# Six probability buffers in an attention's pipeline, and an adaLN row product on two column groups of the array

## The chip, the cores and the metric

The kernel runs on one core of a Trainium2 chip. The metric is the device time of one execution in microseconds (us), the median of several runs. A profiled execution of the same program gives a trace of every instruction on the five engines: TensorE (PE, with its weight loads as PEld), VectorE (DVE), ScalarE (ACT), GpSimd (POOL) and SyncE (SP), which issues most of the transfers.

## What is computed

One step of a two-layer backbone for 128 context tokens and 512 latent tokens (five tiles of 128, t = 0 the context). Two pieces of it matter here. The first is the adaLN modulation of layer 0, half 0, for the two conditioning vectors `c_ctx` and `c`:

```python
def adaln(cvec, w, b):
    return jnp.split(jax.nn.silu(cvec) @ w + b, 6, axis=-1)      # w: (1024, 6144) float32
sh1, sc1, g1, ... = adaln(...)
h = rmsnorm(x, norm1_g) * (1.0 + sc1) + sh1
```

The second is the attention of layer 1: grouped-query attention of 8 heads of 64 on 2 key heads, once over all keys (C) and once over a window with a sink (D):

```python
s = jnp.einsum('bqhgd,bshd->bhgqs', qi, k) * scale
p = jax.nn.softmax(s, axis=-1)                # D: a per-head sink logit stands in the sum too
o = jnp.einsum('bhgqs,bshd->bqhgd', p, v)
```

All data is float32.

## The kernel before

The program is a row of stages with a barrier between them: setup, the first modulation (`modulation`), the projection, the recurrence and the output of the even layer, its expert mixer (`peer`), then the odd layer's projection (`odd_front`), its attention (`attention`), `mix_and_modulate`, a second `peer` and the final norm. Inside a stage each engine has an instruction list written out in the code, and semaphores hold the lists together: an engine works through its list in order and stands at the first instruction whose semaphore has not come.

`modulation`, the first working stage. The weights for the 3072 columns of shift, scale and gate come in six pieces of 512 columns (2 MB each) into a ring of two slots. The first two pieces are loaded by the setup stage; piece n is loaded by SP when the products of piece n-2 are complete (`rows_full`, L413). For each piece TensorE multiplies eight 128-row slices of the weights with the two conditioning vectors (L435: stationary 128x2, moving 128x512) and accumulates them in partitions 0 and 1 of one PSUM bank. The trace shows each float32 product as two matmul records, so 16 for a piece. VectorE adds the bias (L487), and TensorE then spreads the two rows of the piece before over all 128 partitions (`wide`, L425), which VectorE copies to their places (L478, L481). When all six are there, the five tiles of `x` are normalized and modulated (L497, L499) and turned.

`attention`. There are 80 units (t, C or D, head), in 40 pairs. A unit at t = 0 has one key block; C at t > 0 has five blocks (640 keys), D has three at t = 1 and t = 4 and four at t = 2 and 3. A unit goes through these steps:

- scores, TensorE (`scores`, L2221 the local keys, L2228 the cached ones), into one of two PSUM places, by the parity of the unit. The scores of a pair wait until the exponentials of the pair before are done (`exp_ready`), or, for D at t > 0, until its maxima are (`max_ready`), since D's scores are copied out with a mask.
- maximum, VectorE (`maximum`: mask L2297, maximum L2301, sign and scale L2303 or L2306).
- exponential with its sum, ScalarE (`exps`, L2349; for D also the sink's, L2352), into a probability buffer.
- reciprocal of the sum, VectorE (`invert`, L2317 for D, L2318).
- multiplication of the probabilities with it, GpSimd (L2274).
- turning the blocks, TensorE (`turn`, L2237), into one PSUM place; it waits for GpSimd (`normed`) and for the evacuation of the unit before (`probsT_used`).
- evacuation of the turned blocks, ScalarE (`evacuate`, L2362).
- product with the values, TensorE (`weigh`, L2253), for a set of eight units in two parts, whose two key heads go to partitions 0 to 63 and 64 to 127 of a bank; VectorE copies it out (`output`, L2328).

Per pair p TensorE's list has: turn unit 2p-4, scores of pair p, turn unit 2p-3, and in two of four pairs a part of `weigh`. ScalarE's has: evacuate 2p-4, exponential 2p, evacuate 2p-3, exponential 2p+1. VectorE's has: maximum 2p, reciprocal 2p-2, maximum 2p+1, reciprocal 2p-1, and in one of four pairs `output`. Each unit's probability buffer is one of four.

SP issues in this stage 40 copies of 1 MB from memory to memory for the next `peer`, with no wait between them.

Of the kernel before, what the change touches and what calls it, by code (L numbers as in the profile page):

```python
# [15 lines left out]
ALU = mybir.AluOpType  # L16
# [370 lines left out]
def modulation(nc, s, m, a, l, half, early):  # L387

    D, KD, T = s.D, s.KD, s.T
    NCH = 3 * D // 512  # L390
    per_row = D // 512
    ring = two_slots(m, s, (0, KD * 512))
    first_landed = list(m.early.n)
# [10 lines left out]
    with phase(nc, "w_landed*2 bias_landed gain_landed rows_full row_ready wide_full wide_used chain_a chain_v "  # L404
# [11 lines left out]
        @block.tensor  # L416
        def _(pe):
            def wide(n):

                pe.wait_ge(S.row_ready, n + 1)  # L420
                for st in range(2):
                    i = 2 * n + st
                    if i >= 4:
                        pe.wait_ge(S.wide_used, i - 3)
                    pe.matmul(m.ps[:, 2 + i % 4, :], m.pick[:, st, :], rows[:, n * 512:(n + 1) * 512],  # L425
                              start=True, stop=True).then_inc(S.wide_full, 1)

            for n in range(NCH):
                if n < 2:
                    pe.wait_ge(m.early.sems[n], 16 * first_landed[n])  # L430
                else:
                    pe.wait_ge(S.w_landed[n % 2], 16 * (n // 2))
                    pe.wait_ge(S.row_ready, n - 1)
                for k in range(KD):
                    mm = pe.matmul(m.ps[0:2, n % 2, :], m.cT[:, k, :], ring[n % 2][:, k, :],  # L435
                                   start=(k == 0), stop=(k == KD - 1))
                mm.then_inc(S.rows_full, 1)
                if n >= 1:
                    wide(n - 1)
# [27 lines left out]
        def _(dve):  # L467
# [16 lines left out]
            dve.wait_ge(S.gain_landed, 16)  # L484
            for n in range(NCH):
                dve.wait_ge(S.rows_full, n + 1)
                dve.tensor_tensor(rows[:, n * 512:(n + 1) * 512], m.ps[0:2, n % 2, :],  # L487
                                  bias[:, n * 512:(n + 1) * 512], ALU.add).then_inc(S.row_ready, 1)
                if n >= 1:
                    widened(n - 1)  # L490
            widened(NCH - 1)
# [1655 lines left out]
def attention(nc, s, m, a, j, l, early):  # L2147
# [7 lines left out]
    v = odd_views(s, m)  # L2155
    hd = v.hd
    SCALE = hd ** -0.5
    GROUP = 4
    window = m.arena[:, 0:512].rearrange("p (c n) -> p c n", c=4)
    probs = m.arena[:, 512:3072].rearrange("p (b n) -> p b n", b=4)  # L2160
    turned_words = T * GROUP * P
    probsT = [words.rearrange("p (c h n) -> p c h n", c=T, h=GROUP) for words in (
        m.arena[:, 3072:3072 + turned_words], m.arena[:, 3072 + turned_words:3072 + 2 * turned_words],
        m.h[:, 1:5].rearrange("p t d -> p (t d)")[:, 0:turned_words])]
    assert 3072 + 2 * turned_words <= QKV_AT and turned_words <= 4 * s.D
    masked = m.h[:, 0, :].rearrange("p (b n) -> p b n", b=2)
    sink, neg_sink = m.small[:, 0:8], m.small[:, 8:16]
    big, neg, total, own, inv = (m.small[:, 16 + 4 * i:20 + 4 * i] for i in range(5))
# [30 lines left out]
    with phase(nc, "small_landed signs scores_full chain_v max_ready exp_ready inv_ready normed probsT_full probsT_used "  # L2199
# [9 lines left out]
        def _(pe):  # L2209
# [21 lines left out]
            def turn(i):  # L2231
                t, kind, h = units[i]
                pe.wait_ge(S.normed, i + 1)
                if i >= 1:
                    pe.wait_ge(S.probsT_used, i)
                for c in range(len(blocks(t, kind))):
                    mm = pe.transpose(m.ps[:, 4 + c // 4, (c % 4) * P:(c % 4 + 1) * P],  # L2237
                                      probs[:, i % 4, c * P:(c + 1) * P], m.ident[:])
                mm.then_inc(S.probsT_full, 1)

            def weigh(g, part):
# [26 lines left out]

        @block.gpsimd
        def _(pool):  # L2270
            for i, (t, kind, _) in enumerate(units):
                n, k = len(blocks(t, kind)) * P, i % 4
                pool.wait_ge(S.inv_ready, i + 1)
                pool.tensor_tensor(probs[:, k, 0:n], probs[:, k, 0:n], inv[:, k:k + 1].to_broadcast([P, n]),  # L2274
                                   ALU.mult).then_inc(S.normed, 1)

        @block.vector
        def _(dve):
# [5 lines left out]
            def maximum(i):  # L2284

                t, kind, h = units[i]
                n, k = len(blocks(t, kind)) * P, i % 4
# [21 lines left out]
            def invert(i):  # L2309

                _, kind, _ = units[i]
                k = i % 4
                if i >= 4:
                    dve.wait_ge(S.normed, i - 3)
                dve.wait_ge(S.exp_ready, i + 1)
                if kind == "D":
                    c(dve.tensor_tensor(total[:, k:k + 1], total[:, k:k + 1], own[:, k:k + 1], ALU.add))  # L2317
# [22 lines left out]
        @block.scalar  # L2340
        def _(act):
            def exps(i):
                t, kind, h = units[i]
                n, k = len(blocks(t, kind)) * P, i % 4
                act.wait_ge(S.max_ready, i + 1)
                if i >= 4:
                    act.wait_ge(S.probsT_full, i - 3)
                src = masked[:, i % 2, 0:n] if kind == "D" and t > 0 else scores_at(i, n)
                e = nc.scalar.activation(probs[:, k, 0:n], src, ACT.Exp, scale=SCALE, bias=neg[:, k:k + 1],  # L2349
                                         accum_out=total[:, k:k + 1])  # L2350
                if kind == "D":
                    e = nc.scalar.activation(own[:, k:k + 1], neg[:, k:k + 1], ACT.Exp, bias=sink[:, h:h + 1])  # L2352
# [12 lines left out]
            for pair in range(PAIRS + 2):  # L2365
                for i in (2 * pair, 2 * pair + 1):
                    if i >= 4 and i % 2 == 0:
                        evacuate(i - 4)
                    if i < U and i % 2 == 0:
                        exps(i)  # L2370
                    if i >= 4 and i % 2 == 1:
                        evacuate(i - 4)
                    if i < U and i % 2 == 1:
                        exps(i)


# [74 lines left out]
```

## Time and profile before

| | |
|---|---|
| median of 3 runs | 4606.71 us (4606.09 to 4613.48) |
| profiled execution, its own time | 4603.73 us |
| its span, first to last instruction | 4601.9 us |
| the modulation, first product to first turn | 16.8 to 76.3 us of the span |
| the attention, first scores to the next stage | 2583.5 to 2795.9 us of the span |
| mean granted TensorE clock | 0.951 |

The span is read with the busy shares beside it: TensorE is busy for nine tenths of it, mostly in the two `peer` stages, which the change does not touch. So what the change is worth has to be read inside the two stages above.

### The profile page before, as it was taken

The page shows a single profiled execution, that of the slowest core. Times are in us where ns is not written, and L with a number is a line of the kernel's source. Part 1 is how long each engine was busy: PE and PEld are TensorE (multiplying, and loading weights), DVE is VectorE, ACT ScalarE, POOL GpSimd, SP SyncE. Part 2 cuts the span into 40 slices and gives each one's busy share as a digit, 9 for nine tenths or more (in the row PEclk, how much of TensorE's full clock was granted, in tenths as well). Part 3 has the DMA queues.
Part 4 walks back from the last instruction along what each step waited for, and adds up shares of the span by engine and source line. Part 5 has one row for each costly group of instructions (what it writes and reads, how often), then busy time and mean ns, then how long its engine had stood idle before and what let it go on. Part 6 is the DMA issues. An engine that isn't in the chain of part 4 may idle for free. (4 is left out here: it accounts for less than half of the span.)

```text
span 4601.9 us, 42282 instructions
## 1 busy us (share of the span) xinstructions
PE 4165.8 (91%) x14022; PEld 2358.7 (51%) x14022; DVE 3175.1 (69%) x6012; ACT 938.6 (20%) x2042; POOL 1365.3 (30%) x1267
## 2 busy tenths in 40 slices
PE   7997779898999999999997678989999999999997
PEld 2556757555656554444443344755565564444443
DVE  3885755899888875655653454689888886655655
ACT  1212212102535330000002352210253451000000
POOL 0003600243111344545421240024211144544542
PEclk9998889999999999999998789999999999999998
DMA  6875854697767899999979573569776699999995
GB/s 203 273 248 160 274 167 83 208 318 273 256 223 251 304 371 390 387 391 383 391 272 310 175 214 96 126 215 330 257 251 222 237 351 373 392 386 389 386 390 216
DMA packets 613063, 1281.93 MB, mean 279 GB/s; under 512 B 41784, under 2 KB 356280, under 8 KB 606574
## 3 DMA queue, kind: packets, MB, share of 16 engines
q1 hardware_dynamic: 405944, 627.91, 41.2%
q0 software_dynamic: 147456, 536.94, 32.6%
q10 hardware_dynamic: 59448, 114.40, 6.6%
q8 instruction: 113, 1.85, 0.2%
q14 instruction: 102, 0.84, 0.1%
HBM read 1174.96 MB, written 238.36 MB: 307 GB/s over the span
## 5 line engine op out<-in xcount | busy, mean ns | idle before, releaser
L1511 PE MATMUL ps<-hT,arena 128*128 128x384 f32 x4096 | 1379.3, 496 | 89.4 <-DVE arena L1754 89.0
L1511 PEld LDWEIGHTS ps<-hT,arena 128*128 128x128 f32 x4096 | 783.7, 194 | 632.4 <-DVE arena L1754 92.1
L1451 POOL DMA_INDIRECT arena<-in_peer_v,small x512 | 551.7, 1078 | 1410.4 <-DVE mod_shift L1781 1318.6
L1447 POOL DMA_INDIRECT arena<-in_peer_u,small x512 | 590.6, 1154 | 778.5 <-DVE tail L1763 449.5
L1558 PE MATMUL ps<-arena 128*128 128x512 f32 x1536 | 693.4, 613 | 85.2 <-DMA arena<-in_peer_v 85.2
L1558 PE MATMUL ps<-arena,mod_scale 128*128 128x512 f32 x1536 | 664.4, 593 | 0.0
L1781 DVE SCALAR_TENSOR_TENSOR mod_shift<-arena,tail,mod_shift 128x1024 f32<-128x1024 f32 x508 | 651.4, 1282 | 12.2 <-DVE h L1726 1.0
L1763 DVE CUSTOM_DVE_ANT_0 arena<-arena,h 128x1024 f32<-128x1024 f32 x512 | 617.0, 1214 | 16.8 <-DMA arena<-in_peer_u,small 13.1
L1558 PEld LDWEIGHTS ps<-arena 128*128 128x128 f32 x1536 | 300.5, 197 | 476.4 <-issue 474.5
L1558 PEld LDWEIGHTS ps<-arena,mod_scale 128*128 128x128 f32 x1536 | 292.5, 190 | 366.7 <-issue 366.0
L1788 DVE TENSOR_TENSOR arena<-arena 128x384 f32<-128x384 f32 x128 | 71.2, 556 | 535.0 <-DMA arena<-act_rows 535.0
L1754 DVE STREAM_TRANSPOSE arena<-arena 128x1024 f32<-128x1024 f32 x256 | 317.7, 1241 | 171.3 <-PE ps L1511 170.4
L1587 ACT ACTIVATE arena<-ps 128x384 f32<-128x384 f32 x256 | 125.5, 490 | 971.3 <-PE ps L1511 971.3
L1490 PE MATMUL ps<-hT,arena 128*128 128x256 f32 (+1 forms) x1024 | 287.3, 435 | 2.4 <-DMA arena<-in_peer_w_q 2.4
L1627 ACT ACTIVATE tail<-tail 128x8 f32<-128x8 f32 x64 | 13.3, 208 | 1330.0 <-DVE tail L1763 1325.5
L1606 ACT ACTIVATE arena<-arena,h 128x128 f32<-128x128 f32 x768 | 234.9, 388 | 38.7 <-ACT arena L1587 38.7
L1490 PEld LDWEIGHTS ps<-hT,arena 128*128 128x128 f32 x1024 | 191.2, 192 | 73.7 <-DMA arena<-in_peer_w_q 2.7
L600 PE MATMUL ps<-hT,arena 128*128 128x512 f32 x384 | 199.6, 602 | 2.2 <-PEq L70 2.2
L813 POOL TENSOR_TENSOR arena<-arena 128x320 f32<-128x320 f32 x56 | 65.0, 1161 | 457.4 <-POOLq L70 405.6
L1528 PEld LDWEIGHTS ps<-arena,mod_scale 128*128 128x128 f32 x1536 | 186.7, 192 | 25.3
L1616 ACT ACTIVATE arena<-ps 128x512 f32<-128x512 f32 x192 | 185.6, 1063 | 17.3 <-PE ps L1528 17.3
L1528 PE MATMUL ps<-arena,mod_scale 128*128 128x128 f32 x1536 | 187.0, 275 | 0.0
(299 smaller groups left out, 3891.2 us busy)
## 6 DMA issues: line engine op xcount, KB each, us to landing
u_blocks<-in_peer_u SPq DMA_DIRECT2D x128, 1024.0 KB, 12.9
arena<-u_blocks SPq DMA_DIRECT2D x256, 512.0 KB, 5.4
arena<-in_peer_v SPq DMA_DIRECT2D x128, 1024.0 KB, 12.4
act_rows<-arena ACTq DMA_DIRECT2D x256, 192.0 KB, 4.2
gate_rows<-arena ACTq DMA_DIRECT2D x48, 1024.0 KB, 6.8
arena<-gate_rows SPq DMA_DIRECT2D x32, 1536.0 KB, 40.8
arena<-in_w_mod SPq DMA_DIRECT2D x72, 512.0 KB, 6.3
arena<-in_peer_w_q SPq DMA_DIRECT2D x64, 512.0 KB, 11.6
```

Source lines behind the costliest of these rows:

```text
L600: pe.matmul(m.ps[:, b, :], lhsT, m.hT[:, k, 0:512], start=first, stop=end)
L1447: pool.indirect_dma_start(u_rows[:, p % U_ROWS], None, u_table, at).then_inc(m.u_landed[p % U_ROWS], 16)
L1451: pool.indirect_dma_start(v_rows[:, p % V_ROWS], None, v_table, at).then_inc(m.v_landed[p % V_ROWS], 16)
L1490: mm = pe.matmul(m.ps[:, c % 2, 0:end - first], w[:, k, c % 4 * P:(c % 4 + 1) * P], m.hT[:, k, first:end], start=(k == 0), stop=(k == KD - 1))
L1511: mm = pe.matmul(m.ps[:, i % 4, 0:ND], u_turned[:, i % 2, k], m.hT[:, k, N0:N], start=(k == 0), stop=(k == KD - 1))
L1528: mm = pe.matmul(m.ps[:, 6 + half, c * P:(c + 1) * P], hot_j[:, n % 2, tok], hot_i[:, n % 2, tok], start=True, stop=True)
L1558: mm = pe.matmul(m.ps[:, o, :], w_in[k // ABLOCK % 2][:, k % ABLOCK, t * P:(t + 1) * P], v_in[v % V_SLOTS][:, k % VBLOCK, half * 512:(half ...
L1606: e = nc.scalar.activation(one, one, ACT.Copy, scale=chosen[:, 2, at:at + 1])
L1616: nc.scalar.activation(gates[:, g % 2, :, at:at + 4].rearrange("p i t -> p t i"), m.ps[:, 6 + half, :].rearrange("p (t i) -> p t i", t=4), ...
L1754: dve.transpose(u_turned[:, i % 2].rearrange("p c (m a) -> p m c a", m=4), u_raw[:, i % U_SLOTS].rearrange("p m (c b) -> p m c b", b=32)). ...
L1763: dve.tensor_tensor_reduce(row, row, m.h[:, p // P], 1.0, 0.0, ALU.mult, ALU.add, dots[:, half % 2, j:j + 1]).then_inc(S.dotted, 1)
L1781: dve.scalar_tensor_tensor(y, row, by, y, ALU.mult, ALU.add).then_inc(S.dve_added, 1)
```

## The change

In `modulation` the eight products of a piece no longer accumulate all in partitions 0 and 1: the even ones do, the odd ones accumulate in partitions 32 and 33 of the same bank. VectorE adds both sums, in two instructions in place of one.

In `attention` there are six probability buffers in place of four (the two new ones in a free part of `h`), the five small vectors have six columns each, and turning and evacuating come a pair later: unit 2p-6 and 2p-5 in pair p. `weigh` and `output` move a pair later with them. VectorE's list has both reciprocals of a pair ahead of the next pair's two maxima. ScalarE's list is written in another form, with the same alternation.

```diff
 def modulation(nc, s, m, a, l, half, early):
                 for k in range(KD):
-                    mm = pe.matmul(m.ps[0:2, n % 2, :], m.cT[:, k, :], ring[n % 2][:, k, :],
-                                   start=(k == 0), stop=(k == KD - 1))
+                    part = QUADRANT * (k % 2)
+                    mm = pe.matmul(m.ps[part:part + 2, n % 2, :], m.cT[:, k, :], ring[n % 2][:, k, :],
+                                   start=(k < 2), stop=(k >= KD - 2))
                 mm.then_inc(S.rows_full, 1)
...
-                dve.tensor_tensor(rows[:, n * 512:(n + 1) * 512], m.ps[0:2, n % 2, :],
-                                  bias[:, n * 512:(n + 1) * 512], ALU.add).then_inc(S.row_ready, 1)
+                row = rows[:, n * 512:(n + 1) * 512]
+                c(dve.tensor_tensor(row, m.ps[0:2, n % 2, :], bias[:, n * 512:(n + 1) * 512], ALU.add))
+                dve.tensor_tensor(row, m.ps[QUADRANT:QUADRANT + 2, n % 2, :], row, ALU.add).then_inc(S.row_ready, 1)
...
 def attention(nc, s, m, a, j, l, early):
-    GROUP = 4
+    GROUP, DEPTH = 4, 6
...
-            for pair in range(PAIRS + 4):
-                if 0 <= 2 * pair - 4 < U:
-                    turn(2 * pair - 4)
+            for pair in range(PAIRS + 5):
+                if 0 <= 2 * pair - 6 < U:
+                    turn(2 * pair - 6)
                 if pair < PAIRS:
                     scores(pair)
-                if 0 <= 2 * pair - 3 < U:
-                    turn(2 * pair - 3)
-                if pair >= 6 and (pair - 6) % 4 < 2:
-                    weigh((pair - 6) // 4, (pair - 6) % 4)
+                if 0 <= 2 * pair - 5 < U:
+                    turn(2 * pair - 5)
+                if pair >= 7 and (pair - 7) % 4 < 2:
+                    weigh((pair - 7) // 4, (pair - 7) % 4)
...
-            for pair in range(PAIRS + 5):
+            for pair in range(PAIRS + 6):
+                for i in (2 * pair, 2 * pair + 1):
+                    if 2 <= i < U + 2:
+                        invert(i - 2)
                 for i in (2 * pair, 2 * pair + 1):
                     if i < U:
                         maximum(i)
-                    if 2 <= i < U + 2:
-                        invert(i - 2)
-                if pair >= 8 and pair % 4 == 0:
+                if pair >= 9 and pair % 4 == 1:
                     output(pair // 4 - 2)
...
-                if i >= 4:
-                    act.wait_ge(S.probsT_full, i - 3)
+                if i >= DEPTH:
+                    act.wait_ge(S.probsT_full, i - DEPTH + 1)
...
+            for i in range(U + 6):
+                if i >= 6:
+                    evacuate(i - 6)
+                if i < U:
+                    exps(i)
```

Where instructions stand now is shown at three places. VectorE's list at the start of `modulation`, before: a row addition for each piece, with the copies of the piece before behind it.

```order
L487 TENSOR_TENSOR arena<-ps,arena 2x512 x2
L481 COPY mod_shift<-ps 128x512 x2
L487 TENSOR_TENSOR arena<-ps,arena 2x512
L481 COPY mod_shift<-ps 128x512 x2
L487 TENSOR_TENSOR arena<-ps,arena 2x512
```

The same place of the change (its line numbers are a few higher):

```order
L489 TENSOR_TENSOR arena<-ps,arena 2x512
L490 TENSOR_TENSOR arena<-ps,arena 2x512
L489 TENSOR_TENSOR arena<-ps,arena 2x512
L490 TENSOR_TENSOR arena<-ps,arena 2x512
L482 COPY mod_shift<-ps 128x512 x2
L489 TENSOR_TENSOR arena<-ps,arena 2x512
L490 TENSOR_TENSOR arena<-ps,arena 2x512
```

Each piece has a second row addition, in front of the copies.

VectorE's list in the middle of `attention`, two pairs of kind C before the change (the maximum is TENSOR_REDUCE, its sign and scale TENSOR_SCALAR):

```order
L2301 TENSOR_REDUCE small<-ps 128x1
L2303 TENSOR_SCALAR small<-small 128x1
L2318 RECIPROCAL small<-small 128x1
L2301 TENSOR_REDUCE small<-ps 128x1
L2303 TENSOR_SCALAR small<-small 128x1
L2318 RECIPROCAL small<-small 128x1
```

The same place of the change:

```order
L2323 RECIPROCAL small<-small 128x1 x2
L2306 TENSOR_REDUCE small<-ps 128x1
L2308 TENSOR_SCALAR small<-small 128x1
L2306 TENSOR_REDUCE small<-ps 128x1
L2308 TENSOR_SCALAR small<-small 128x1
```

The reciprocals of a pair are no longer between and behind the next pair's maxima, but together in front of them.

TensorE's list at the end of `attention`, from the last pair's scores on, before the change (L2237 are the turns, three blocks each; L2253 is `weigh`):

```order
L2228 MATMUL ps<-arena 128x128 x2
L2237 MATMUL ps<-ident,arena 128x128 x3
L2253 MATMUL ps<-arena 64x512
L2253 MATMUL ps<-h,arena 64x512
L2253 MATMUL ps<-arena 64x512
L2253 MATMUL ps<-h,arena 64x512
L2237 MATMUL ps<-ident,arena 128x128 x12
L2253 MATMUL ps<-arena 64x512 x6
```

The end of the same list with the change, from the last row of `weigh`'s first part for the set before:

```order
L2258 MATMUL ps<-h,arena 64x512
L2242 MATMUL ps<-ident,arena 128x128 x6
L2258 MATMUL ps<-arena 64x512
L2258 MATMUL ps<-h,arena 64x512
L2258 MATMUL ps<-arena 64x512
L2258 MATMUL ps<-h,arena 64x512
L2242 MATMUL ps<-ident,h 128x128 x6
L2242 MATMUL ps<-ident,arena 128x128 x6
L2258 MATMUL ps<-arena 64x512 x6
```

Two more units are turned behind the last scores, and a part of `weigh` stands between two pairs of turns there.

## Rows read from the trace of the kernel before

**Rows 1.** Timeline, first modulation: start, length (us), engine, line, tile, count, [idle before <-releaser].

```profile
16.81 16.85 PE L435 MATMUL ps<-arena,silu_c 128*2 128x512 f32 x32 [16.81 <-DMA arena<-in_w_mod]
...
22.74 0.12 PEld L435 LDWEIGHTS ps<-arena,silu_c 128*2 128x2 f32 x1 [0.72 <-issue]
23.20 0.09 PEld L435 LDWEIGHTS ps<-arena,silu_c 128*2 128x2 f32 x1 [0.34 <-issue]
...
26.82 0.37 SPq L413 DMA_DIRECT2D arena<-in_w_mod  x1
...
69.06 3.70 PE L425 MATMUL ps<-arena,pick_row 2*128 2x512 f32 x8
...
69.17 0.68 DVE L487 TENSOR_TENSOR arena<-ps,arena 2x512 f32<-2x512 f32 x1 [6.26 <-PE ps L435]
```

**Rows 2.** Transfers of weights: L413's four to landing; all packets from 10 to 22 us.

```profile
DMA to landing us min/median/max: 8.1/8.2/8.3
...
DMA packets 2773, 4.53 MB, mean 377 GB/s; under 512 B 656, under 2 KB 656, under 8 KB 2771
```

**Rows 3.** Timeline of TensorE in `weigh`: products to two column groups.

```profile
2689.45 0.59 PE L2253 MATMUL ps<-h,arena 128*64 128x512 f32 x1
2689.46 0.59 PE L2253 MATMUL ps<-arena 128*64 128x512 f32 x1
2689.88 0.59 PE L2253 MATMUL ps<-h,arena 128*64 128x512 f32 x1
```

**Rows 4.** Waits in attention: who <- whom: us in total, times, longest.

```profile
PEld ps L2237 <- POOL arena L2274: 70.1, 39, 3.0
...
PE ps L2237 <- ACT arena L2362: 28.6, 19, 2.8
...
PE ps L2237 <- ACT h L2362: 14.2, 8, 2.5
...
PE ps L2237 <- POOL arena L2274: 10.0, 7, 2.1
```

**Rows 5.** Timeline, one pair of kind C (t = 3), full clock.

```profile
2712.89 1.13 PE L2221 MATMUL ps<-arena 64*128 64x512 f32 x4
...
2714.27 0.82 DVE L2301 TENSOR_REDUCE small<-ps 128x1 f32<-128x640 f32 x1 [3.26 <-PE ps L2228]
...
2715.32 0.79 ACT L2349 ACTIVATE arena<-ps,small 128x640 f32<-128x640 f32 x1 [1.62 <-DVE small L2303]
...
2716.10 0.69 ACT L2362 ACTIVATE arena<-ps 128x640 f32<-128x640 f32 x1
...
2716.69 0.80 ACT L2349 ACTIVATE arena<-ps,small 128x640 f32<-128x640 f32 x1
...
2717.63 0.59 PE L2221 MATMUL ps<-arena 64*128 64x384 f32 x2
```

**Rows 6.** Timeline, one pair of kind D (t = 3), full clock.

```profile
2735.63 0.92 PE L2221 MATMUL ps<-arena 64*128 64x384 f32 x4
...
2738.49 0.72 ACT L2349 ACTIVATE arena<-h,small 128x512 f32<-128x512 f32 x1 [2.16 <-DVE small L2306]
...
2739.40 0.57 ACT L2362 ACTIVATE h<-ps 128x512 f32<-128x512 f32 x1
2740.09 0.21 DVE L2306 TENSOR_SCALAR small<-small 128x1 f32<-128x1 f32 x1
2740.12 0.63 PE L2237 MATMUL ps<-ident,arena 128*128 128x128 f32 x4 [0.90 <-ACT h L2362]
...
2740.68 0.70 PE L2221 MATMUL ps<-arena 64*128 64x512 f32 x2
```

**Rows 7.** Timeline, a turn at the end of attention.

```profile
2786.20 0.52 PE L2237 MATMUL ps<-ident,arena 128*128 128x128 f32 x3 [0.67 <-ACT arena L2362]
```

**Rows 8.** Attention, t = 2, t = 3: bounds, us, busy PE, PEld, DVE, ACT, POOL, clock, DMA.

```profile
2651.50:2697.30 45.80, 33.18 (x166) 18.28 (x165) 25.62 (x72) 23.36 (x57) 17.57 (x17) 0.85 1.06 313
2697.30:2740.70 43.40, 32.91 (x175) 17.59 (x174) 25.76 (x72) 23.93 (x57) 18.25 (x17) 0.88 0.65 199
```

More of the change, by code:

```diff
@@ L389, in modulation @@
     D, KD, T = s.D, s.KD, s.T
-    NCH = 3 * D // 512
+    NCH, QUADRANT = 3 * D // 512, 32
     per_row = D // 512
@@ L2157, in attention @@
     SCALE = hd ** -0.5
-    GROUP = 4
+    GROUP, DEPTH = 4, 6
     window = m.arena[:, 0:512].rearrange("p (c n) -> p c n", c=4)
-    probs = m.arena[:, 512:3072].rearrange("p (b n) -> p b n", b=4)
+    wide = T * P
+    rest = m.h[:, 1:5].rearrange("p t d -> p (t d)")
+    probs = [m.arena[:, 512 + i * wide:512 + (i + 1) * wide] for i in range(4)] \
+        + [rest[:, T * GROUP * P + i * wide:T * GROUP * P + (i + 1) * wide] for i in range(DEPTH - 4)]
     turned_words = T * GROUP * P
@@ L2163, in attention @@
         m.arena[:, 3072:3072 + turned_words], m.arena[:, 3072 + turned_words:3072 + 2 * turned_words],
-        m.h[:, 1:5].rearrange("p t d -> p (t d)")[:, 0:turned_words])]
-    assert 3072 + 2 * turned_words <= QKV_AT and turned_words <= 4 * s.D
+        rest[:, 0:turned_words])]
+    assert 3072 + 2 * turned_words <= QKV_AT and turned_words + (DEPTH - 4) * wide <= 4 * s.D
     masked = m.h[:, 0, :].rearrange("p (b n) -> p b n", b=2)
     sink, neg_sink = m.small[:, 0:8], m.small[:, 8:16]
-    big, neg, total, own, inv = (m.small[:, 16 + 4 * i:20 + 4 * i] for i in range(5))
+    big, neg, total, own, inv = (m.small[:, 16 + DEPTH * i:16 + DEPTH * (i + 1)] for i in range(5))
     units = [(t, kind, h) for t in range(T) for kind in "CD" for h in range(8)]
@@ L2237, in turn @@
                     mm = pe.transpose(m.ps[:, 4 + c // 4, (c % 4) * P:(c % 4 + 1) * P],
-                                      probs[:, i % 4, c * P:(c + 1) * P], m.ident[:])
+                                      probs[i % DEPTH][:, c * P:(c + 1) * P], m.ident[:])
                 mm.then_inc(S.probsT_full, 1)
@@ L2271, in _ @@
             for i, (t, kind, _) in enumerate(units):
-                n, k = len(blocks(t, kind)) * P, i % 4
+                n, k = len(blocks(t, kind)) * P, i % DEPTH
                 pool.wait_ge(S.inv_ready, i + 1)
-                pool.tensor_tensor(probs[:, k, 0:n], probs[:, k, 0:n], inv[:, k:k + 1].to_broadcast([P, n]),
+                pool.tensor_tensor(probs[k][:, 0:n], probs[k][:, 0:n], inv[:, k:k + 1].to_broadcast([P, n]),
                                    ALU.mult).then_inc(S.normed, 1)
@@ L2286, in maximum @@
                 t, kind, h = units[i]
-                n, k = len(blocks(t, kind)) * P, i % 4
+                n, k = len(blocks(t, kind)) * P, i % DEPTH
                 dve.wait_ge(S.scores_full, i + 1)
@@ L2311, in invert @@
                 _, kind, _ = units[i]
-                k = i % 4
-                if i >= 4:
-                    dve.wait_ge(S.normed, i - 3)
+                k = i % DEPTH
+                if i >= DEPTH:
+                    dve.wait_ge(S.normed, i - DEPTH + 1)
                 dve.wait_ge(S.exp_ready, i + 1)
@@ L2343, in exps @@
                 t, kind, h = units[i]
-                n, k = len(blocks(t, kind)) * P, i % 4
+                n, k = len(blocks(t, kind)) * P, i % DEPTH
                 act.wait_ge(S.max_ready, i + 1)
-                if i >= 4:
-                    act.wait_ge(S.probsT_full, i - 3)
+                if i >= DEPTH:
+                    act.wait_ge(S.probsT_full, i - DEPTH + 1)
                 src = masked[:, i % 2, 0:n] if kind == "D" and t > 0 else scores_at(i, n)
-                e = nc.scalar.activation(probs[:, k, 0:n], src, ACT.Exp, scale=SCALE, bias=neg[:, k:k + 1],
+                e = nc.scalar.activation(probs[k][:, 0:n], src, ACT.Exp, scale=SCALE, bias=neg[:, k:k + 1],
                                          accum_out=total[:, k:k + 1])
@@ L2363, in evacuate @@
                     .then_inc(S.probsT_used, 1)
[L2365 to L2374, printed above, removed]
+            for i in range(U + 6):
[3 more added lines that the diff above has]
+                    exps(i)
 GRID_W, ROPE_THETA, HEAD_DIM = 64, 10000.0, 64
```

## Prediction

> **What bounds the two stages now.** I read the page first (it says that most of the span lies in stages that the change leaves alone), then the timeline of the first 100 us, the list of waits in the attention, and the timeline of the attention pair by pair. The chain of waits that ended last holds only the final norm, so it says nothing here.
>
> In the modulation TensorE is the bound. It starts when the first piece has landed, at 16.81, and the first two pieces, 32 matmul records, run without a break [rows 1]. A record takes one step. Up to 22.8 a step takes 0.84 us (0.12 + 0.72), from 23.20 on 0.43 us (0.09 + 0.34), that is 1.2 GHz and then 2.4 GHz. A piece is 16 steps, 6.9 us; with the spreading of the row before (3.70 / 2 = 1.85 us) and small gaps the period is 8.9 us, and the sixth piece's products end at 69.0, where the last spreading begins [rows 1]. The loads are nearly as slow: 8.2 us from issue to landing, issued 0.18 us after a piece ends (16.81 to 23.20 are eight steps, eight more end at 26.64, issue at 26.82) [rows 1, 2].
>
> In the attention no engine is full. A naive reading of the waits puts the blame on GpSimd: the weight loads of the turns waited 70.1 us for it. But the matmuls of the same turns, which carry the other wait, were released by ScalarE's evacuation for 28.6 + 14.2 us and by GpSimd for only 10.0 us in 7 cases [rows 4]. The timeline decides. In a C pair each step follows the one before: scores to first maximum 1.38 us, to first exponential 1.05, to the evacuation behind it 0.78, to the second exponential 0.59, to the next scores 0.94; the sum is 4.74, the whole period [rows 5]. No reciprocal and no GpSimd is in it. In a D pair: scores to first exponential 2.86, to the evacuation behind it 0.91, to the turn that it releases 0.72, to the next scores 0.56; the sum is 5.05, again the whole period [rows 6].
>
> **The modulation's change.** Products to different column groups run side by side: in `weigh` two records start 0.01 us apart and the next pair 0.43 us later, the step of a single record [rows 3]. Those groups are 64 columns wide, these would be 32; I take the same. Then a piece is 8 steps, 3.44 us.
>
> With this the loads become the bound, so I follow them. Piece 0 is 8 slow steps, to 23.2. Load 2 goes out at 23.4 and lands at 31.6. Piece 1 ends at 26.65, load 3 goes out at 26.8 and would land at 35.0, but it stands behind load 2 in one queue: 2.1 MB at 377 GB/s are 5.6 us, so 37.2 [rows 1, 2]. TensorE spreads a row until 28.6 and stands for 3 us. Piece 2 takes 31.6 to 35.05 at full clock. Behind such a wait the clock may be down; I bound the price by nothing and by a whole piece at the slow step (3.4 us) and take half, 1.7, so piece 2 ends at 36.75. Load 4: 36.9 to 45.1. Spreading to 38.6, piece 3 to 42.1. Load 5: 42.3, landing behind load 4 at 45.1 + 5.6 = 50.7. Piece 4: 45.1 to 48.55. Piece 5: 50.7 to 54.2, against 69.0. **The gain is 14.8 us.** At full clock throughout the same steps end at 52.5 (gain 16.5); with pieces 2 and 4 wholly at the slow step they end at 59 (gain 10).
>
> The added additions (six of 0.68 us [rows 1]) hide: a row is wanted a piece later, 3.4 us or more behind. At the end the last row's second addition is ready about 1.5 us after the products, while TensorE is busy with the spreading before it for 1.85 us. Without that cover it would cost 0.7 us once. The next stage's weights, 3.1 MB issued behind load 5, land 8.3 us after it at the same rate, long before the turns are over; what follows is only shifted.
>
> The Trainium skill, page "TensorE: Matmul & The Clock Gate", section "Measured speedup vs the span model", gives a measured 2.38 times for three column groups, less than three. Taken as 0.79 of ideal for two, an estimate from that page, a piece would take 4.3 us; four pieces stand on the path of the loads, so the gain would be some 3.5 us smaller. The pairs in this trace show no such loss, so the sum goes by them.
>
> **The attention's change.** (1) Two more buffers and a turn one pair later take GpSimd out of the turns' wait. Nothing is gained where the evacuation comes last anyway. Bounds: 0 and the 10.0 us that GpSimd released [rows 4]; the evacuation is due in the same tenths of a microsecond (the period sums up without GpSimd), so I take 0.5. (2) Evacuations move by a pair, but ScalarE's list still alternates them with the exponentials, and the turn of an even unit still waits for the evacuation that stands behind the first exponential. So the two chains keep their length: 4.74 and 5.05. (3) The reciprocals leave the space between two maxima. In C the second exponential waits for the evacuation ahead of it in ScalarE's list, in D the next scores wait for the turn: the second maximum's sign is done by 2740.30, the scores start at 2740.68 [rows 6]. So an earlier second maximum gives 0. Its reverse, that reciprocals now stand ahead of the first maximum and wait for the odd exponential, is hidden by the scores, which take 1.38 us to the maximum in C [rows 5]. If an exponential came that late, the maximum would wait too, and the cover be gone: at most some 0.3 us a pair. (4) The list's end grows. Behind the last scores two more units are turned and evacuated, one after the other since there is one turning place: 0.52 + 0.67 = 1.19 us each [rows 7], 2.4 in all. A second part of `weigh`, 8 records in 4 steps of 0.43, stood under the last exponentials and now stands between two turns: 1.7 less the 0.67 that it shares with an evacuation, 1.0. Together 3.4. **Sum: 3.4 - 0.5, about 2.9 us longer.** The memory copies of this stage end during t = 3 (DMA share 1.06, then 0.65) [rows 8] and don't matter.
>
> **Sum.** -14.8 + 2.9 = -11.9 us. The profiled execution took 4603.7 in its own time, so 4591.8 by it; the median of the runs is 3.0 above that, and I forecast the median: 4606.7 - 11.9 = **4594.8 us**. Within 0.2% (9.2 us) is about what a measurement of this kernel can tell from no change.
>
> **Rivals.**
> (A) The attention's waits do shrink: D's 16 pairs at t > 0 fall to where the maxima allow, 0.38 us each (2740.30 for 2740.68) [rows 6], 6.1 us in all; with the longer end the attention gains 2.7. Time 4606.7 - 17.5 = 4589. For it: the 70.1 us. Against: both pair chains add up without GpSimd. Chance 0.12.
> (B) The column groups don't overlap at 32 columns, and the change does not do what it says: pieces stay at 6.9 us, 4609.6. Against: [rows 3]. Chance 0.06.
> (C) Slower. TensorE now waits for each load, and its clock falls to 1.2 GHz and stays there. Eight steps of 0.84 and a spreading of 3.7 make piece 2 end at 38.4, piece 3 at 48.8, piece 4 at 59.3, piece 5 at 69.7, and the last two spreadings take 7.4 for 3.7: the stage loses 4.4 us, with the attention 7.3, time 4614. It decides from where the slow clock costs more than 11.9 us. Against: the spreading and the products follow closely in four of the six pieces. The same page of the Trainium skill, section "HAM oscillation", describes a matmul kernel whose clock drops at each wait for data; no run yet shows it in this stage. Chance 0.05.
> (D) The modulation as forecast, but the attention's slow spells fall worse. The stretches t = 2 and t = 3 do the same work in 45.8 and 43.4 us at a mean clock of 0.85 and 0.88 [rows 8]; 2.4 us for each of four such stretches is 9.6. Time 4604.4. Chance 0.15.
>
> **The numbers.** The forecast has 0.62. Its own range, from the gain's bounds of 16.5 and 10, is 4593 to 4600. The range reaches down past A, to 4587, and up past D, to 4606; B, C and half of what lies beyond A are left out. Faster by over 0.2% (under 4597.5): A and most of the forecast, 0.64. Within 0.2%: the rest of the forecast, D, B and part of C, 0.32. Slower: part of C, 0.04.
>
> **What would show it.** In the trace after: products of a piece starting in pairs 0.43 us apart; load issues near 23.4, 26.8, 37 and 42; TensorE released by the loads in pieces 2 to 5; the last spreading ending near 57 to 58, not 72.8. In the attention: no turn released by GpSimd, but full-clock periods still near 4.7 in C and 5.05 in D, and some 3.4 us more from the last scores to the end. The prediction is wrong if pieces still take 6.9 us, if the pairs' periods fall clearly below those, or if TensorE's clock is down through the modulation.

## The result and the profile after

| | before | changed |
|---|---|---|
| median of 15 runs each, us | 4608.82 (4603.97 to 4613.48) | 4597.74 (4593.70 to 4606.20) |
| ratio, 95% interval | | 0.9978 (0.9970 to 0.9986) |
| profiled execution, its own time, us | 4603.73 | 4602.16 |

The kernel became 10 us faster by the ratio (6.5 to 13.8). Runs of one kernel spread over some 10 us, so the two profiled executions say nothing about the whole; what a stage gained or lost is read inside it.

**The modulation.** TensorE's timeline of the changed kernel, with the same columns as [rows 1] (L436 are the products, L425 the spreading):

```profile
30.84 5.79 PE L436 MATMUL ps<-arena,silu_c 128*2 128x512 f32 x16 [2.76 <-DMA arena<-in_w_mod]
...
38.47 3.60 PE L436 MATMUL ps<-arena,silu_c 128*2 128x512 f32 x16
...
44.95 5.30 PE L436 MATMUL ps<-arena,silu_c 128*2 128x512 f32 x16 [0.97 <-DMA arena<-in_w_mod]
...
52.08 3.60 PE L436 MATMUL ps<-arena,silu_c 128*2 128x512 f32 x16
55.62 3.71 PE L425 MATMUL ps<-arena,pick_row 2*128 2x512 f32 x8
```

A piece now takes 3.60 us at full clock, and the last spreading starts at 55.62 where it started at 69.06 [rows 1]. Two pieces of the same 16 records, the ones that waited for a load, took 5.79 and 5.30. The other two of the last four, at 38.47 and 52.08, have no wait in front of them. The weight loads of the piece at 52.08 show the pairing, as [rows 3] did for `weigh`: two start together, the next two 0.43 us later.

```profile
52.51 0.09 PEld L436 LDWEIGHTS ps<-arena,silu_c 128*2 128x2 f32 x2 [0.34 <-issue]
52.94 0.09 PEld L436 LDWEIGHTS ps<-arena,silu_c 128*2 128x2 f32 x2 [0.34 <-issue]
```

Three of these stretches by engine (columns as in [rows 8]; the third number from the end is the granted clock) give the reason for the two long pieces:

```profile
30.84:36.56 5.72, 5.72 (x17) 0.85 (x17) 0.00 (x0) 0.00 (x0) 0.00 (x0) 0.61 0.81 298
38.47:42.00 3.53, 3.53 (x17) 0.65 (x17) 0.93 (x2) 0.00 (x0) 0.00 (x0) 1.00 1.00 363
44.95:50.17 5.22, 5.22 (x16) 0.83 (x16) 0.00 (x0) 0.00 (x0) 0.00 (x0) 0.67 1.05 390
```

The clock was at its lower level for a part of each piece that began behind a wait, and back at the higher one in the next. That accounts for their length: the 3.53 us of work become 5.8 us at a mean clock of 0.61 and 5.3 at 0.67. At the start of the stage this column is no guide: in the kernel before it shows 1.00 for 16.81 to 22.80, where the steps of [rows 1] are 0.84 us, so the lower level there is read from the steps. The issues of loads 2 to 5 by SP:

```profile
22.78 0.37 SPq L413 DMA_DIRECT2D arena<-in_w_mod  x1
...
26.21 0.37 SPq L413 DMA_DIRECT2D arena<-in_w_mod  x1
...
36.67 0.37 SPq L413 DMA_DIRECT2D arena<-in_w_mod  x1
...
42.11 0.37 SPq L413 DMA_DIRECT2D arena<-in_w_mod  x1
```

The next stage's first product starts at 76.81; before it started at 90.13. The stage gave 13.3 us in this pair of profiles.

**The attention.** The waits of the turns (L2242; columns as in [rows 4]; L2279 is GpSimd, L2368 the evacuation):

```profile
PEld ps L2242 <- issue: 70.8, 53, 3.0
...
PE ps L2242 <- ACT arena L2368: 34.0, 22, 2.8
...
PE ps L2242 <- ACT h L2368: 17.9, 8, 2.8
...
PEld ps L2242 <- POOL arena L2279: 6.5, 12, 1.6
```

This is the clearest reading in the case. The weight loads' 70.1 us behind GpSimd are down to 6.5 (and 1.3 for the two new buffers), and the loads wait 70.8 us for nothing that the profile shows: they stand ahead of matmuls that may not start. Those matmuls waited 28.6 + 14.2 us for the evacuation and 10.0 for GpSimd before [rows 4], 52.8 together; now they wait 34.0 + 17.9 = 51.9 for the evacuation alone, and none of them for GpSimd. The wait has changed its name and kept its length.

A C pair and a D pair at full clock, where [rows 5] and [rows 6] had 4.74 and 5.05 us:

```profile
2692.65 1.13 PE L2226 MATMUL ps<-arena 64*128 64x512 f32 x4
...
2694.03 0.82 DVE L2306 TENSOR_REDUCE small<-ps 128x1 f32<-128x640 f32 x1 [1.17 <-PE ps L2233]
...
2695.08 0.79 ACT L2355 ACTIVATE arena<-ps,small 128x640 f32<-128x640 f32 x1 [1.85 <-DVE small L2308]
...
2695.86 0.59 ACT L2368 ACTIVATE h<-ps 128x512 f32<-128x512 f32 x1
...
2696.34 0.80 ACT L2355 ACTIVATE arena<-ps,small 128x640 f32<-128x640 f32 x1
...
2697.28 0.88 PE L2226 MATMUL ps<-arena 64*128 64x512 f32 x2
...
2727.28 0.92 PE L2226 MATMUL ps<-arena 64*128 64x384 f32 x4
...
2730.14 0.72 ACT L2355 ACTIVATE arena<-h,small 128x512 f32<-128x512 f32 x1 [2.10 <-DVE small L2311]
...
2731.05 0.57 ACT L2368 ACTIVATE h<-ps 128x512 f32<-128x512 f32 x1
...
2731.77 0.63 PE L2242 MATMUL ps<-ident,h 128*128 128x128 f32 x4
...
2732.32 0.70 PE L2226 MATMUL ps<-arena 64*128 64x512 f32 x2
```

C: 1.38 + 1.05 + 0.78 + 0.48 + 0.94 = 4.63 (the evacuation ahead of the second exponential has four blocks here, five in [rows 5]; that is the 0.11, and the kernel before takes 4.63 too for such a pair, with scores at 2697.33 and 2701.96). D: 2.86 + 0.91 + 0.72 + 0.55 = 5.04, the same links as before. Yet the stage is longer. Two stretches, from the ninth pair's scores to the last pair's and from there to the last output, before:

```profile
2607.45:2778.95 171.50, 127.79 (x628) 70.09 (x629) 96.50 (x284) 88.84 (x216) 66.92 (x63) 0.80 0.72 215
2778.95:2794.44 15.49, 9.49 (x44) 3.81 (x43) 7.26 (x24) 4.49 (x12) 3.22 (x4) 0.89 0.01 2
```

and in the changed kernel:

```profile
2597.02:2770.46 173.44, 126.79 (x613) 69.25 (x612) 99.90 (x282) 88.02 (x216) 66.91 (x62) 0.78 0.71 212
2770.46:2790.09 19.63, 14.54 (x62) 5.95 (x61) 7.27 (x22) 5.60 (x14) 2.84 (x4) 0.85 0.01 1
```

The end has 62 matmul records for 44 and took 4.1 us more; the middle took 1.9 more at a lower mean clock. In the end the turns that wait for an evacuation follow each other at 0.52 + 0.67 = 1.19 us, as in [rows 7], and a part of `weigh` (L2258) lies between two of them:

```profile
2778.45 0.52 PE L2242 MATMUL ps<-ident,arena 128*128 128x128 f32 x3 [0.67 <-ACT arena L2368]
...
2780.24 0.59 PE L2258 MATMUL ps<-arena 128*64 128x512 f32 x1
...
2780.76 0.55 PE L2242 MATMUL ps<-ident,h 128*128 128x128 f32 x3
...
```

### The profile page after: what moved, and what is told of

Its sections match the earlier page's. It is cut to its first block and busy times, and to the rows that moved or that the text cites. A ratio compares the mean times of both kernels' runs of the same rounds, so it can differ in the third digit from the quotient of the medians.

```text
span 4600.3 us, 42284 instructions
## 1 busy us (share of the span) xinstructions
PE 4153.6 (90%) x14022; PEld 2352.1 (51%) x14022; DVE 3184.8 (69%) x6018; ACT 938.5 (20%) x2042; POOL 1369.4 (30%) x1267
## 5 line engine op out<-in xcount | busy, mean ns | idle before, releaser
L1629 ACT ACTIVATE tail<-tail 128x8 f32<-128x8 f32 x64 | 13.3, 207 | 1333.4 <-DVE tail L1765 1328.9
```

## Experiments

In all of them "the middle" and "the end" are the two attention stretches just shown, taken from the profile of that kernel.

**The two halves apart.** First the modulation's half alone, then the attention's (each function as in the change, the other as before).

```diff
 e1: modulation() of the change, attention() of before
 e2: modulation() of before, attention() of the change
```

> The modulation's half alone. If the column groups are the whole gain: the stage is 13 to 15 us shorter, the attention as before, ratio to before about 0.997. If the attention had given part of the gain: less than 8 us.

Measured: 4594.09 us, ratio 0.9968 (0.9956 to 0.9980): 14.7 us faster (9.2 to 20.3).

> The attention's half alone. By the chains through ScalarE: 3 to 7 us longer, most of it behind the last scores (3.4 us at full clock), ratio 1.0006 to 1.0015; no turn released by GpSimd any more. If GpSimd's wait had been a bound: 3 us shorter or more, ratio 0.999 or less.

Measured: 4615.31 us, ratio 1.0014 (1.0005 to 1.0023): 6.5 us slower (2.3 to 10.6). The middle and the end of this kernel:

```profile
2611.15:2786.81 175.66, 129.75 (x613) 71.22 (x613) 100.65 (x282) 88.14 (x216) 67.02 (x62) 0.75 0.69 209
2786.81:2806.34 19.53, 14.43 (x62) 5.95 (x61) 7.12 (x22) 5.60 (x14) 2.67 (x4) 0.86 0.00 1
```

So the whole gain is the modulation's, and the attention's half costs time.

**Which part of the attention's half costs it.** Three kernels with the modulation of before: the reciprocals in front alone; the six buffers alone; six buffers and turns a pair later with the old reciprocals.

```diff
 e3
                 for i in (2 * pair, 2 * pair + 1):
-                    if i < U:
-                        maximum(i)
                     if 2 <= i < U + 2:
                         invert(i - 2)
+                for i in (2 * pair, 2 * pair + 1):
+                    if i < U:
+                        maximum(i)
 e5: against the change
-                if 0 <= 2 * pair - 6 < U:
-                    turn(2 * pair - 6)
+                if 0 <= 2 * pair - 4 < U:
+                    turn(2 * pair - 4)
...
 e11: the change with maximum(i), invert(i - 2) in one loop again
```

> Attention with four buffers and turns as before, only VectorE's reciprocals in front of the next maxima. By the chains: C pairs stay at 4.7 and D pairs at 5.05 us at full clock, ratio 1.000. If the space between two maxima counted: D pairs 0.25 us shorter, 16 of them, 4 us or more.

Measured: 4604.95 us, ratio 0.9993 (0.9984 to 1.0002). No difference that can be told, and a D pair at full clock still takes 5.05 us (scores at 2736.11 and 2741.16). Its waits show something that the prediction left out. No matmul of a turn waits for GpSimd any more, the weight loads do so for 10.1 us where before they did for 70.1, and the evacuation accounts for 52.5:

```profile
PE ps L2237 <- ACT arena L2363: 35.4, 24, 2.8
...
PE ps L2237 <- ACT h L2363: 17.1, 9, 2.5
```

So the reciprocals in front, with four buffers and the turns where they were, are enough to take GpSimd out of the turns' wait.

> Attention with six probability buffers, but turned, weighed and put out in the pairs of before, with the reciprocals where they were; modulation of before. Theory: buffers were not what anything waited for (an exponential's buffer was free long before), so the pairs keep 4.7 (C) and 5.05 us (D), the end keeps its length of 15.5 us, and the ratio to before is 1.000 (0.9990 to 1.0010). What the attention half lost (ratio 1.0014 alone) then comes from turning a pair later. Rival: two of the six buffers lie in another place, or GpSimd running further behind lengthens the stage by itself; then the ratio is again 1.0014 with an unchanged end.

Measured: 4609.10 us, ratio 1.0005 (0.9995 to 1.0014), which alone doesn't decide. Its profile does: middle and end are those of before.

```profile
2609.24:2781.50 172.26, 129.05 (x629) 69.83 (x629) 96.48 (x284) 88.84 (x216) 66.98 (x63) 0.80 0.71 212
2781.50:2796.86 15.36, 9.46 (x44) 3.77 (x43) 7.25 (x24) 4.50 (x12) 3.22 (x4) 0.89 0.01 2
```

> The changed attention with its reciprocals back between the maxima: six buffers and turns a pair later alone; modulation of before. Theory: the loss is that of turning a pair later (the end 4.1 us longer, and more of the stretch from the ninth to the last pair at the slow clock), so it stays: ratio 1.0014 (1.0006 to 1.0022), the end 19.5 us, the stretch 174 to 176 us at a mean clock near 0.76. Rival: the reciprocals in front are what put the slow spells there; then the stretch is back at 169 to 172 us at 0.80 and the ratio is 1.0008 or less, the end alone.

Measured: 4612.21 us, ratio 1.0006 (0.9997 to 1.0015): by itself it fits theory and rival alike. The profile is the theory's:

```profile
2609.73:2785.17 175.44, 129.98 (x613) 71.57 (x613) 96.52 (x284) 88.62 (x216) 66.48 (x62) 0.74 0.69 209
2785.17:2804.78 19.61, 14.23 (x62) 5.91 (x61) 7.36 (x24) 5.59 (x16) 3.69 (x5) 0.85 0.00 1
```

The list of waits of this kernel needs care. It names GpSimd for 11.9 us of the turns' matmuls, in this row for instance:

```profile
2713.12 0.63 PE L2240 MATMUL ps<-ident,h 128*128 128x128 f32 x4 [2.01 <-POOL arena L2277]
```

The turn reads a buffer in `h`, and the multiplication named wrote one in `arena`: another unit's, which ended at 2712.98, when the evacuation that the turn does wait for ended too. Compared unit by unit, every turn here begins 2.5 us or more behind the end of its own multiplication. So six buffers with later turns also take GpSimd out of the wait, without the reciprocals; the buffers alone (e5) do not: there some turns begin 0.05 us behind it.

With the profiles of the other runs that keep ScalarE's alternation there are five without the later turns (before, e1, e3, e5, e7) and four with them (after, e2, e6, e11):

| | middle, us | its mean clock | end, us |
|---|---|---|---|
| turns as before, five profiles | 168.9 to 172.3, mean 170.9 | 0.80 to 0.83 | 15.1 to 16.8, mean 15.8 |
| turns a pair later, four profiles | 173.4 to 175.7, mean 174.8 | 0.74 to 0.78 | 19.3 to 19.6, mean 19.5 |

The ranges don't overlap. The later turns cost 3.7 us at the end and 3.9 in the middle, where TensorE's clock was lower. At full clock no kind of pair became longer: at t = 3 the C pairs of both groups take 4.63 us, or 5.40 with the first part of `weigh` among them (4.74 for the pair of [rows 5]), and the D pairs 5.26, or 5.04 to 5.05 for the last. The border between the two stretches hides some of this. With the later turns a part of `weigh` has moved behind the last pair's scores, into the end. Up to the 37th pair's scores the stretch measures 151.4 to 156.6 us with the turns as before and 158.1 to 160.3 with the later ones, some 5 us more; behind it 15.6 to 17.6 and 15.2 to 15.3. What the later turns cost in both stretches together, 7.6 us, does not depend on the border.

**Is ScalarE's list the chain?** The prediction said that nothing is gained because evacuations and exponentials still alternate. Then taking the alternation away must shorten the pairs. This kernel has e3's reciprocals, four buffers, and both evacuations of a pair ahead of both exponentials.

```diff
                 for i in (2 * pair, 2 * pair + 1):
-                    if i >= 4 and i % 2 == 0:
-                        evacuate(i - 4)
-                    if i < U and i % 2 == 0:
-                        exps(i)
-                    if i >= 4 and i % 2 == 1:
+                    if i >= 4:
                         evacuate(i - 4)
-                    if i < U and i % 2 == 1:
+                for i in (2 * pair, 2 * pair + 1):
+                    if i < U:
                         exps(i)
```

> e3 with ScalarE's list in another order: both evacuations of a pair, then both exponentials; four buffers, turns as before. By the chains: the evacuation that releases the next pair's turn no longer stands behind the first exponential, so in C the second exponential follows the first at once (0.3 us and more off 4.74) and in D the scores come with the second maximum (0.6 off 5.05); 7 to 12 us shorter in all, ratio 0.9975 to 0.9985. If GpSimd is the bound: it is later relative to the turns than ever, and nothing is gained or some us lost.

Measured: 4595.64 us, ratio 0.9972 (0.9960 to 0.9984): 12.9 us faster (7.4 to 18.4), a little beyond the 7 to 12 expected. The middle is 160.75 us, and the matmuls of the turns (here L2237) wait 21.8 us for the evacuation and 0.9 for GpSimd, where those of before and after wait 52 in all:

```profile
PE ps L2237 <- ACT arena L2363: 14.6, 21, 1.7
...
PE ps L2237 <- ACT h L2363: 7.2, 10, 0.9
```

A C pair falls to 4.30 us at full clock (scores at 2738.81, the next at 2743.11), where the same pair of before takes 4.63; the pair of [rows 5] falls from 4.74 to 4.39. The D pair of [rows 6] falls from 5.05 to 4.46 (2729.88 and 2734.34), the 0.6 expected.

```profile
2738.81 1.13 PE L2221 MATMUL ps<-arena 64*128 64x512 f32 x4 [0.83 <-ACT arena L2350]
...
2743.11 0.70 PE L2221 MATMUL ps<-arena 64*128 64x512 f32 x2 [0.85 <-ACT arena L2350]
```

The same list with the reciprocals left between the maxima:

> The kernel before with ScalarE's list changed alone: both evacuations of a pair ahead of both exponentials; reciprocals stay between the maxima, four buffers. Theory: the order of ScalarE's list is what shortens the pair, and the reciprocals only trim it: in D the next scores wait for the second maximum, which then stands 0.07 to 0.26 us later, and GpSimd starts each normalisation later, so 2 to 5 us of the 12.9 are lost: ratio 0.998 (0.997 to 0.999), the stretch from the ninth to the last pair's scores 163 to 166 us against 160.8 with the reciprocals in front and 171.5 before. Rival: the whole gain is the list's order: ratio 0.9972, 161 us. Other rival: with late reciprocals GpSimd binds and nothing is gained: ratio 1.000, 171 us.

Measured: 4602.87 us, ratio 0.9989 (0.9980 to 0.9998), the middle 164.58 us: the size expected. But the reason given first, the later second maximum, is not what the waits show. GpSimd has taken the turns over:

```profile
PE ps L2237 <- POOL arena L2274: 42.6, 31, 2.5
PE ps L2237 <- ACT arena L2362: 3.1, 4, 1.4
```

Here the name is right: 30 of the 79 turns behind the first begin within 0.1 us of the end of their own multiplication, the evacuation ahead of them already done. With the reciprocals in front (e4) the same wait for GpSimd is 0.9 us. So they do have a worth, once the evacuation no longer comes last: GpSimd starts earlier. Under the old list the evacuation still comes last, and they give nothing that can be measured (e3).

And the same list on the changed attention, six buffers and later turns:

> The changed attention (six buffers, turns a pair later, reciprocals in front) with ScalarE's list changed so that both evacuations of a pair stand ahead of both exponentials; modulation of before. Theory: the turns' slack toward GpSimd is of no use, the pair is then bound by maxima, exponentials and the evacuations ahead of them as with four buffers, and the longer end costs its 4.1 us again: the stretch from the ninth to the last pair's scores 159 to 164 us, the end 19.5 us, ratio 0.998 (0.9973 to 0.9990), that is behind the same list with four buffers (0.9972). Rival: once ScalarE's list is no longer the chain, GpSimd is (turns with four buffers start within half a microsecond of a normalisation's end), and turning a pair later pays: the stretch 155 us or less, ratio 0.9965 or less.

Measured: 4593.74 us, ratio 0.9969 (0.9957 to 0.9981). The middle is 155.31 us, as the rival said, the end 19.89:

```profile
2611.98:2767.29 155.31, 113.83 (x613) 61.33 (x613) 100.06 (x281) 89.38 (x214) 66.06 (x61) 0.87 0.78 238
2767.29:2787.18 19.89, 14.80 (x61) 6.06 (x61) 7.30 (x24) 6.46 (x17) 3.31 (x4) 0.84 0.00 1
```

But the rival's reason is not in the trace: the full-clock C pair is 4.30 us as in e4 (scores at 2702.32 and 2706.63), and in both kernels the turns' matmuls wait 0.9 us for GpSimd. Of the 5.4 us that the middle is shorter than e4's, 3.3 lie behind the 37th pair's scores (13.9 us for 17.2), where the part of `weigh` moved into the end; the other 2.2 (141.4 for 143.5) come with a clock of 0.88 where e4 had 0.84. What the later turns give in the middle here they lose at the end. I had expected this kernel to be behind e4; the two ratios can't be told apart.

**Are the loads the modulation's bound now?** The changed kernel with four slots for the weights in place of two, and the kernel before with the same four slots and one column group.

```diff
-                sp.wait_ge(S.rows_full, n - 1)
-                sp.dma_start(ring[n % 2], columns(a.w_mod[l], half * NCH + n)).then_inc(S.w_landed[n % 2], 16)
+                if n >= 4:
+                    sp.wait_ge(S.rows_full, n - 3)
+                sp.dma_start(ring[n % 4], columns(a.w_mod[l], half * NCH + n)).then_inc(S.w_landed[n], 16)
```

> The changed kernel with four slots for the modulation's weights in place of two, so that loads 2 and 3 go out when the stage starts and 4 and 5 behind pieces 0 and 1. Theory: with two column groups the loads bind, and they bind by being issued late: each waited for a piece to end and took 8 us more. With four slots landings follow each other at 5.6 us from piece 1 on, the clock need not fall in a wait, piece 5 ends near 49 in place of 55.6, and the next stage starts some 6 to 7 us sooner than the 76.8 of the changed kernel: ratio to before 0.9963 where the changed kernel has 0.9978. Rival: TensorE's own work (3.4 us of products and 1.85 of spreading a piece, part of it at the slow clock) or the memory is the bound; then piece 5 still ends near 54 to 56 and the ratio is 0.9978.

Measured: 4595.54 us, ratio 0.9972 (0.9962 to 0.9981); the changed kernel's 0.9978 lies within. The profile shows half of what was expected: the last spreading starts at 51.91 (55.62 in the changed kernel), the next stage at 73.53 (76.81).

```profile
29.28 6.38 PE L438 MATMUL ps<-arena,silu_c 128*2 128x512 f32 x16 [1.41 <-DMA arena<-in_w_mod]
...
37.50 3.60 PE L438 MATMUL ps<-h,silu_c 128*2 128x512 f32 x16
...
48.38 3.60 PE L438 MATMUL ps<-arena,silu_c 128*2 128x512 f32 x16
51.91 3.79 PE L427 MATMUL ps<-arena,pick_row 2*128 2x512 f32 x8
```

One wait is left, and the piece behind it again is slow; from 37.50 to 48.38 there are two periods of 5.44 us, products and spreading without a break. With the loads early TensorE is the bound again.

> The kernel before with the same four slots and nothing else: products stay in one column group. Theory: TensorE was the bound before the change (pieces of 6.9 us and spreading of 1.85, without a break for want of data), so earlier loads give nothing: ratio 1.000 (0.9990 to 1.0010), and the first modulated tile is where it was, near 73.8. Rival: the loads were the bound before too; then the ratio is 0.9985 or less and the order in which the two edits are made does not matter.

Measured: 4608.67 us, ratio 1.0003 (0.9993 to 1.0012). Pieces take 7.03 us, with no wait behind the second, and the last spreading starts at 68.28: the loads were not the bound before.

```profile
34.72 7.03 PE L437 MATMUL ps<-arena,silu_c 128*2 128x512 f32 x16
```

**Both gains together.** The modulation of e6 and the attention of e4.

```diff
 e8: modulation() of e6, attention() of e4
```

> The modulation on two column groups with four slots, and the attention of before with four buffers, reciprocals in front of the maxima and ScalarE's list with both evacuations ahead of both exponentials. Theory: the two gains add up, since the stages are apart: about 21 us from the modulation (14.7 by the run of the modulation alone and 6 to 7 by the four slots) and 12.9 from the attention: 4574, ratio 0.9925 (0.991 to 0.9945). Rival: the four slots give nothing (the rival of the run before last): ratio 0.994.

Measured: 4577.28 us, ratio 0.9932 (0.9919 to 0.9946): 31 us faster than before (25 to 37), and the fastest kernel of the study. In its profile the middle is 159.83 us, and the next stage behind the modulation starts at 73.73. That is 16.4 us sooner than before, not the 21 of the expectation, which counted 6 to 7 us for the four slots where e6's profile shows 3.3.

## Why the prediction was right, and where a term was off

The forecast of 4594.8 us, 0.9974 of the median before, stands against a measured 4597.74 and 0.9978 (0.9970 to 0.9986). Point by point:

- **Two column groups side by side.** Right: two records a step of 0.43 us, 3.60 us a piece (3.44 forecast from the steps alone). Rival B is out.
- **The loads become the bound.** Right for two of the four pieces behind the first two, those at 30.84 and 44.95. The pieces at 38.47 and 52.08 follow the spreading without a wait, where the list of signs had all four released by their loads. The times are close, with the issues at 22.78, 26.21, 36.67 and 42.11 for 23.4, 26.8, 36.9 and 42.3, and three of the four starts within 0.8 us: 30.84, 38.47 and 44.95 for 31.6, 38.6 and 45.1. The last, 52.08 for 50.7, was not set by its load but by the piece before it.
- **The price of the clock.** Too small: 1.7 us for one piece. The piece at 30.84 took 5.79 for 3.60, 2.2 us more, but its load had come 0.8 earlier. The piece at 44.95, which was given no price, took 5.30, 1.7 more; that and the spreading behind it last until 52.08, beyond the last load. So the last products ended 1.4 us later than forecast (55.6 for 54.2), and the stage gained 13.3 in the profile for 14.8; the run of this half alone gives 14.7 (9.2 to 20.3).
- **Rival C**, the clock staying at 1.2 GHz, did not come: it was back at 1.00 in the piece behind each slow one. The Trainium skill, page "TensorE: Matmul & The Clock Gate", section "HAM oscillation — how this bites in real kernels", describes a kernel that is slow for 1.67 us behind each wait for data; half of that, 0.83 us, would be the loss of one wait, an estimate from that page. The trace agrees that a loss follows each of these two waits and that the clock comes back, and not on the size: 1.7 and 2.2 us.
- **GpSimd out of the turns' wait.** The 0.5 us taken was right to be small: 52.8 us of waiting became 51.9, which no median here can weigh. Compared unit by unit in the trace before, a turn's own multiplication came last for six turns only, by some 0.9 us together; of the 10.0 us of the upper bound the evacuation, which ended nearly as late, keeps the rest. What the step left out is that the reciprocals alone do the same (e3). Rival A is out for this kernel; e9 and e4 show that GpSimd does count when ScalarE's list no longer hides it.
- **The two chains keep their length.** Right at full clock, 4.63 and 5.04, and the cause is shown: without the alternation, and nothing else changed, the middle falls from 171.5 to 164.6 us (e9), and with GpSimd kept out of the way as well to 160.8 (e4).
- **The longer end.** 3.4 forecast; 4.1 between these two profiles, 3.7 in the means.
- **The mis-sized term** is the attention's sum of 2.9. It took the middle as unchanged once the chains were, but with the later turns more of it ran at the lower clock: 3.9 us in the means. That is rival D's mechanism, at less than half of its price of 9.6. Measured, the half costs 6.5 us by e2 (2.3 to 10.6) and some 7.6 by the profiles. Both misses, this one and the price of the clock in the modulation, have one sign, and the measured median lies 2.9 us above the forecast, on the same side. By the profiles they come to 1.5 + 4.7 = 6.2 us, so it is in part luck that the median lies as near as it does; medians of this kernel can't weigh them more finely.

What stays open: why the later turns lower the clock in the middle. Neither the buffers (e5) nor the reciprocals (e11) do it; `weigh` moved a pair together with the turns, and the two were not tried apart. With the other order of ScalarE's list (e10) the later turns did not lower it.

## What to carry to other kernels

A wait that the list of waits lays at one engine's door may be no one's gain: sum the links of one period from start to start, and what is not in the sum can be removed without effect for as long as the sum stays the longest (GpSimd's 70 us became 70 us of nothing; under the other list, in e9, GpSimd came last). And look whether the releaser named belongs to the unit that waits. To shorten such a period change the order of the list through which its links pass: here another order of ScalarE's list, with the reciprocals in front, was worth 12.9 us, where two more buffers and a deeper pipeline cost 6.5. And a deeper pipeline is paid at its end, by each unit still to be drained.

## What was not expected of the hardware

The time lost behind a wait for a load does not follow the length of the wait. Waits of 0.92 (e1), 0.93 (e8), 0.97, 1.41 (e6), 2.63 (e1) and 2.76 us were followed by pieces of 5.30, 5.16, 5.30, 6.38, 5.26 and 5.79 us in place of 3.60. The wait of 1.41 cost 2.8 us more in the piece behind it, twice its own length; one of 0.21 us in e1 cost nothing. In the changed kernel the clock fell during the wait of 2.76 (mean 0.57 from 28.08 to 30.84) and only behind the one of 0.97 (1.00 from 43.98 to 44.95, 0.50 from 46.0 to 48.5).

Nor is a wait needed. In e8 the last spreading, with no wait ahead of it, took 5.01 us where the changed kernel's took 3.71, and the granted clock in it fell from 1.00 (52 to 53 us) to 0.50 (54 to 55). Its row is the second here; the first is the piece behind the wait of 0.93:

```profile
29.48 5.16 PE L438 MATMUL ps<-arena,silu_c 128*2 128x512 f32 x16 [0.93 <-DMA arena<-in_w_mod]
...
50.89 5.01 PE L427 MATMUL ps<-arena,pick_row 2*128 2x512 f32 x8
```

So a short wait of TensorE on its path can be followed by a loss greater than the idle time that the profile shows, but what sets off the fall of the clock these runs don't tell.
